# Decayed linear-attention mixer: two heads' key-value products in one full-width matmul, and a transposed output path for the sample group

**Profiler page.** One profiled execution on the slowest core, in us unless ns is written; L12 is line 12 of the kernel. 1 busy time (PEld: TensorE's weight loads), 2 busy tenths in 40 slices (PEclk: granted clock), 3 DMA queues, 4 the chain that ended last, 5 costly groups with the idle time before them and its releaser, 6 DMA issues. The chain is left out here.

```text
span 2879.3 us, 55037 instructions
## 1 busy us (share of the span) xinstructions
PE 2598.7 (90%) x21400; PEld 1536.3 (53%) x21400; DVE 1361.7 (47%) x3074; ACT 930.4 (32%) x2709; POOL 768.7 (27%) x845
## 2 busy tenths in 40 slices
PE   7989999997599997698999999984899999999997
PEld 2334444444356542343444444453778787878783
DVE  3220313110377853694462635543566666666635
ACT  2532323222111110443231222214545454545431
POOL 1330101000311110354010000002664646565531
PEclk9899999999699997799999999996999999999977
DMA  7341212011664442454111111116322222222212
GB/s 265 114 141 43 88 37 77 30 66 59 180 223 156 147 135 88 111 157 125 52 60 55 62 63 45 56 36 175 98 83 76 83 75 83 77 80 87 56 38 73
DMA packets 264269, 270.37 MB, mean 94 GB/s; under 512 B 32126, under 2 KB 199438, under 8 KB 264015
## 3 DMA queue, kind: packets, MB, share of 16 engines
q1 hardware_dynamic: 185948, 219.50, 23.6%
q10 hardware_dynamic: 78112, 47.87, 6.1%
HBM read 179.96 MB, written 87.36 MB: 93 GB/s over the span
## 5 line engine op out<-in xcount | busy, mean ns | idle before, releaser
L518 PE MATMUL inc_b<-inc_h,inc_w_hi 128*128 128x512 bf16 (+3 forms) x1920 | 484.1, 347 | 26.2 <-DVE inc_h L462 15.6
L518 PE MATMUL inab_b<-inab_wt,inab_h 128*128 128x512 f16 (+1 forms) x1632 | 361.2, 384 | 13.0 <-POOL inab_wt L498 13.0
L518 PE MATMUL inc_b<-inc_h,inc_w_lo 128*128 128x512 bf16 (+1 forms) x960 | 314.5, 346 | 0.0
L518 PEld LDWEIGHTS inc_b<-inc_h,inc_w_hi 128*128 128x128 f16 x1920 | 169.8, 99 | 211.3 <-DVE inc_h L462 16.3
L518 PEld LDWEIGHTS inab_b<-inab_wt,inab_h 128*128 128x128 bf16 (+3 forms) x1632 | 162.2, 100 | 210.1 <-issue 25.4
L518 PE MATMUL inc_b<-inc_w_hi,inc_h 128*128 128x512 f16 (+3 forms) x816 | 176.2, 313 | 15.0 <-POOL inc_w_lo L498 14.3
L518 PE MATMUL inab_b<-inab_h,inab_wc_hi 128*128 128x512 bf16 (+3 forms) x720 | 181.0, 346 | 8.9 <-DVE inab_h L462 8.0
L1770 DVE SCALAR_TENSOR_TENSOR inc_acc<-inc_ub,inc_taps,inc_acc 128x512 f32<-128x512 f32 (+1 forms) x240 | 167.5, 698 | 8.6
L1685 ACT ACTIVATE inc_ub<-inc_b 128x512 f32<-128x512 f32 x96 | 57.3, 597 | 312.7 <-PE inc_b L518 312.7
L518 PEld LDWEIGHTS inc_b<-inc_h,inc_w_lo 128*128 128x128 f16 x960 | 93.7, 99 | 92.8 <-issue 3.8
L768 ACT ACTIVATE inab_vz<-inab_b 128x512 f32<-128x512 f32 (+1 forms) x68 | 40.6, 597 | 288.2 <-PE inab_b L518 284.5
(11 more groups left out here) (403 smaller groups left out, 5428.2 us busy)
## 6 DMA issues: line engine op xcount, KB each, us to landing
tmp_qkv<-inc_so SPq DMA_DIRECT2D x96, 256.0 KB, 2.0
mixc_qkv<-tmp_qkv SPq DMA_DIRECT2D x15, 1536.0 KB, 7.7
inc_stage<-in_w_in_c ACTq DMA_DIRECT2D x32, 512.0 KB, 4.6
inab_wt<-in_w_ada SPq DMA_DIRECT2D x6, 2048.0 KB, 10.7
inab_stage<-in_w_in_ab ACTq DMA_DIRECT2D x24, 512.0 KB, 4.3
mixab_cw<-in_w_ada ACTq DMA_DIRECT2D x6, 2048.0 KB, 8.7
inab_x<-in_x_prompt SPq DMA_DIRECT2D x16, 512.0 KB, 5.0
tmp_v<-inab_vz SPq DMA_DIRECT2D x32, 256.0 KB, 3.6
```

Of the source, the lines that this page charges most:

```text
L518: last = nc.tensor.matmul(dst, lhs(a, k), rhs(b, k), start=(k == 0 and i == 0), stop=(k == KT - 1 and i == len(PASSES) - 1))
```

**Timings so far.**

| measure | before |
|---|---|
| median of 3 runs (lowest to highest) | 2881.07 us (2878.12 to 2885.83) |
| profiled execution: own time / span | 2881.07 us / 2879.3 us |
| TensorE matmul busy | 2598.7 us (90%) |
| VectorE busy | 1361.7 us (47%) |
| ScalarE busy | 930.4 us (32%) |
| GpSimd busy | 768.7 us (27%) |
| TensorE busy in 860 to 1000 us (prompt tiles of this phase) | 136.91 of 140.00 us, clock 1.00 |
| VectorE busy in the same stretch | 112.15 of 140.00 us |

**Computes.**

```python
def chunked_gated_linear_attn(q, k, v, log_g, s0):
    # S_t = diag(exp(log_g_t)) S_{t-1} + k_t v_t^T  and  o_t = q_t^T S_t, in chunks
    ...
    o_intra = jnp.einsum('nbhij,nbhjv->nbhiv', scores, vc)
    def step(S, xs):
        q_d, k_o, v_c, bl = xs
        o_inter = jnp.einsum('bhik,bhkv->bhiv', q_d, S)
        S = S * jnp.exp(bl)[:, :, 0, :, None] + jnp.einsum('bhjk,bhjv->bhkv', k_o, v_c)
        return S, o_inter
    ...
# then: o is normalised per head, gated by silu(z), multiplied by w_out; y -> sandwich norm, gate, residual
```

**Modification.** The k^T v product of a pair becomes one matmul with all 128 key columns against the values of both heads, 256 columns; the blocks that mix two heads are computed and not read. The result of a prompt tile fills `kv0` and `kv1`, that of a sample pair four banks, and VectorE reads the wanted blocks with one addition for each half of the partitions and each bank. As `kv0` is now written by these products, the turn of the next tile's keys waits for the state update. For the sample tile the outputs are made transposed, with the sequence's state as weights and its 8 query columns as moving data; ScalarE copies and VectorE adds the two parts in `oi`, and TensorE turns them back. The mask of queries `qm` and its clearing go away.

```diff
@@
     rs = ph.sb("rs", [P, H])
     on = ph.sb("on", [P, H, DV])
     b_even, b_odd, o_even, o_odd, kv0, kv1, y0, y1 = ph.banks(["be", "bo", "oe", "oo", "kv0", "kv1", "y0", "y1"])
-    sbank, obank = (b_even, b_odd), (o_even, o_odd)
+    sbank, obank, kvbank = (b_even, b_odd), (o_even, o_odd), (kv0, kv1)
     s = ph.sem
     tab_in, gate_in, gn_in, oT_hi = s("tab_in"), s("gate_in"), s("gn_in"), s("oT_hi")
     tile_in = [s("tile_in0"), s("tile_in1")]
-    init, within = s("init"), s("within")
+    init, start = s("init"), s("start")
     turned, ktok_ready, scored, masked, s1_ready, o_done = s("k_turned"), s("ktok_ready"), s("scored"), s("masked"), s("s1_ready"), s("o_done")
     kv_done, state_ready = s("kv_done"), s("state_ready")
     var_ready, mean_eps, rs_ready, on_ready, o_turned, oT_ready = s("var_ready"), s("mean_eps"), s("rs_ready"), s("on_ready"), s("o_turned"), s("oT_ready")
@@
     Ss = [ph.sb(f"Ss{i}", [P, NSEQ, DV]) for i in range(PAIRS)]
     fin = Finish(nc, ph, (y0, y1), io["w_out_ab"], Ss, io["x1"], io["x1_s"])
     dec_s = ph.sb("dec_s", [P, PAIRS, NSEQ])
-    vm_room = [ph.sb(f"vm{i}", [P, PAIRS * 9 * NS]) for i in range(2)]
-    vm = [a[0:NS, 0:NSEQ * 2 * DV].rearrange("n (s d) -> n s d", s=NSEQ) for a in vm_room]
-
-    qm = vm_room[1][:].rearrange("p (g c) -> p g c", g=PAIRS)
-    qm_diag = vm_room[1][:].rearrange("p (g s c) -> p g s c", g=PAIRS, s=NSEQ)[:, :, :, 0:LSEQ]
+    vm = [ph.sb(f"vm{i}", [NS, NSEQ, 2 * DV]) for i in range(2)]
+    oi = ph.sb("oi", [P, H, NS])
 
     cT = ph.sb("cT", [P, KT, C9])
     cT_in, vm_ready = s("cT_in"), s("vm_ready")
@@
     gpre, gpost = ph.sb("gpre", [C9, D]), ph.sb("gpost", [C9, D])
     cond = Cond(nc, ph, 1, io, io["modT"], [a[:] for a in ring], mod[:], gpre[:], gpost[:], qk[1][:].rearrange("p g n -> p (g n)"),
                 z[1][0:NS].rearrange("p h d -> p (h d)"), cT, tv["ident"], tv["sel"], tv["sel_s"],
-                (kv1, kv1, y0, y1, y0, y1), o_even, (o_odd, y0, y1, o_even))
+                (kv1, o_odd, y0, y1, y0, y1), o_even, (o_odd, y0, y1, o_even))
     block = ph.block()
 
     def turned_o(i, n):
@@
         pool.memset(fin.mhalf[:], -0.5).then_inc(fin.half_set, 1)
         pool.memset(sc[0][:], 0.0)
         pool.memset(sc[1][:], 0.0)
-        pool.memset(vm_room[1][:], 0.0)
         pool.memset(S[:], 0.0).then_inc(init, 1)
         pool.wait_ge(fin.half_set, 1)
 
@@
         ktok_copy(nt, NS)
         cond.load(act, 4)
 
+        act.wait_ge(o_done, nt + 1)
+        oi4 = oi[:].rearrange("p (g e) n -> p g e n", e=2)
+        for e in range(2):
+            last = act.activation(oi4[:, :, e, :], sbank[e][:, 0:PAIRS * NS].rearrange("p (g n) -> p g n", n=NS), ACT.Copy)
+        last.then_inc(start, 1)
         cond.load(act, 5)
         oT_copy(nt, NS)
         cond.take(act)
@@
 
         def update(t, par):
             dve.wait_ge(kv_done, t + 1)
-            chain.link(dve.tensor_tensor(U[:], S1[:], kv1[:].rearrange("p (g d) -> p g d", g=PAIRS), ALU.add))
+            for e in range(2):
+                rows = slice(e * DKA, (e + 1) * DKA)
+                for i in range(2):
+                    kv = kvbank[i][:].rearrange("p (g e d) -> p g e d", g=2, e=2)[rows, :, e, :]
+                    last = dve.tensor_tensor(U[rows, 2 * i:2 * i + 2, :], S1[rows, 2 * i:2 * i + 2, :], kv, ALU.add)
+            chain.link(last)
             dve.tensor_tensor(S[:], U[:], bc(dec[par][:, 4:8].unsqueeze(2), [P, PAIRS, DV]), ALU.mult).then_inc(state_ready, 1)
 
         def oT_rest(t, n):
@@
                               bc(tv["seq"][0:NS, :].unsqueeze(2), [NS, NSEQ, 2 * DV]), ALU.mult).then_inc(vm_ready, 1)
 
         chain.turn(5 * nt)
-        dve.wait_ge(tile_in[0], 64 * (nt // 2 + 1))
-        dve.tensor_copy(qm_diag, qk[0][:, 0:PAIRS, 0:NS].rearrange("p g (s l) -> p g s l", l=LSEQ))
         dve.wait_ge(scored, nt + 1)
         dve.wait_ge(o_done, nt)
         for e in range(2):
@@
         last.then_inc(masked, 1)
         cond.add(dve, 1)
         by_sequence(0)
-        dve.wait_ge(o_done, nt + 1)
-        src = lambda h: head(obank, h)[0:NS]
+        by_sequence(1)
+        dve.wait_ge(start, 1)
+        chain.link(dve.tensor_tensor(oi[:], oi[:], obank[0][:].rearrange("p (h n) -> p h n", n=NS), ALU.add))
+        dve.sem_inc(s1_ready, 1)
+        dve.wait_ge(o_done, nt + 2)
+        src = lambda h: obank[1 - h // 4][0:NS, (h % 4) * DV:(h % 4 + 1) * DV]
         stats(nt, NS, src)
         norm_gate(nt, 0, NS, src)
         cond.add(dve, 2)
         oT_rest(nt, NS)
         cond.add(dve, 3)
-        by_sequence(1)
 
         dve.wait_ge(sm_in, 16 * PAIRS)
         for p in range(PAIRS):
             dve.wait_ge(kv_done, nt + p + 1)
-            for i, kv in enumerate((kv0, kv1)):
-                part = Ss[p][:, 4 * i:4 * i + 4, :]
-                last = dve.tensor_tensor(part, part, kv[:].rearrange("p (s d) -> p s d", s=4), ALU.add)
+            sv = [kv0, kv1, b_even, b_odd]
+            for i in range(4):
+                for e in range(2):
+                    rows = slice(e * DKA, (e + 1) * DKA)
+                    kv = sv[i][:].rearrange("p (s e d) -> p s e d", s=2, e=2)[rows, :, e, :]
+                    last = dve.tensor_tensor(Ss[p][rows, 2 * i:2 * i + 2, :], Ss[p][rows, 2 * i:2 * i + 2, :], kv, ALU.add)
             chain.link(last)
             dve.tensor_tensor(Ss[p][:], Ss[p][:], bc(dec_s[:, p, :].unsqueeze(2), [P, NSEQ, DV]), ALU.mult).then_inc(state_ready, 1)
             if p < 2:
@@
 
         def turn_k(t, par, half, n):
             pe.wait_ge(tile_in[par], 64 * (half + 1))
-            wait(pe, ktok_ready, t)
+            wait(pe, state_ready, t)
             for p in range(PAIRS):
                 last = nc.tensor.transpose(kv0[0:n, p * P:(p + 1) * P], qk[par][:, 4 + p, 0:n], ident)
             last.then_inc(turned, 1)
@@
 
         def key_values(t, par):
             pe.wait_ge(ktok_ready, t + 1)
-            wait(pe, state_ready, t)
             for p in range(PAIRS):
-                for e in range(2):
-                    rows = slice(e * DKA, (e + 1) * DKA)
-                    last = nc.tensor.matmul(kv1[rows, p * DV:(p + 1) * DV], ktok[:, p, rows], v[par][:, 2 * p + e, :], start=True, stop=True)
+                last = nc.tensor.matmul(kvbank[p // 2][:, (p % 2) * 256:(p % 2 + 1) * 256], ktok[:, p, :],
+                                        v[par][:, 2 * p:2 * p + 2, :], start=True, stop=True)
             last.then_inc(kv_done, 1)
 
         def turn_o(t, n):
@@
                 rows = slice(e * DKA, (e + 1) * DKA)
                 last = nc.tensor.matmul(sbank[e][0:NS, p * NS:(p + 1) * NS], q[rows, 4 + p, 0:NS], q[rows, p, 0:NS], start=True, stop=True)
         last.then_inc(scored, 1)
+        pe.wait_ge(on_ready, nt)
         cond.chunk(pe, 1)
         pe.wait_ge(masked, nt + 1)
         pe.wait_ge(sm_in, 16 * PAIRS)
-        pe.wait_ge(on_ready, nt)
-        dst = lambda e, p: obank[e][0:NS, p * P:(p + 1) * P]
         for p in range(PAIRS):
             for e in range(2):
-                last = nc.tensor.matmul(dst(e, p), sc[e][0:NS, p, 0:NS], v[0][0:NS, 2 * p + e, :], start=p == 0, stop=False)
-        last.then_inc(within, 1)
-        pe.wait_ge(within, 1)
-        for sq in range(NSEQ):
-            for p in range(PAIRS):
-                for e in range(2):
-                    rows = slice(e * DKA, (e + 1) * DKA)
-                    last = nc.tensor.matmul(dst(e, p), qm[rows, p, sq * NS:(sq + 1) * NS], Ss[p][rows, sq, :],
-                                            start=False, stop=sq == NSEQ - 1 and p == PAIRS - 1)
+                rows = slice(e * DKA, (e + 1) * DKA)
+                nc.tensor.matmul(obank[0][:, (2 * p + e) * NS:(2 * p + e + 1) * NS], v[0][0:NS, 2 * p + e, :], sc[e][0:NS, p, 0:NS],
+                                 start=True, stop=True)
+                for sq in range(NSEQ):
+                    last = nc.tensor.matmul(sbank[e][:, p * NS + sq * LSEQ:p * NS + (sq + 1) * LSEQ], Ss[p][rows, sq, :],
+                                            q[rows, p, sq * LSEQ:(sq + 1) * LSEQ], start=True, stop=True)
+        last.then_inc(o_done, 1)
+        pe.wait_ge(s1_ready, nt + 1)
+        for h in (4, 5, 6, 7, 0, 1, 2, 3):
+            last = nc.tensor.transpose(obank[1 - h // 4][0:NS, (h % 4) * DV:(h % 4 + 1) * DV], oi[:, h, :], ident)
         last.then_inc(o_done, 1)
         pe.wait_ge(fin.gated, nt)
         cond.chunk(pe, 2)
@@
         for p in range(PAIRS):
             pe.wait_ge(vm_ready, p + 1)
             pe.wait_ge(state_ready, nt + p)
-            for i, kv in enumerate((kv0, kv1)):
-                for e in range(2):
-                    rows = slice(e * DKA, (e + 1) * DKA)
-                    last = nc.tensor.matmul(kv[rows, :], ktok[0:NS, p, rows], vm[p % 2][:, 4 * i:4 * i + 4, e * DV:(e + 1) * DV], start=True, stop=True)
+            sv = [kv0, kv1, b_even, b_odd]
+            for i in range(4):
```

(1 more changed line is left out.)

**Effect.** Run time went up by 1.3%.

The changed kernel takes 2921.88 us (median of 4 runs, 2914.44 to 2927.62), the kernel before 2883.45 us in the same comparison: a ratio of 1.0129, 95% interval 1.0099 to 1.016. It is slower by some 38 us, more than the forecast of 25 us, and above its range.

A forecast was written before the change was run, and what follows sets the result against it. TensorE was taken to set the pace in the prompt tiles, busy 136.91 of 140.00 us. The sum was 2881 + 14 (prompt tiles) + 11 (sample tile: state products and way back) = 2906 us, range 2894 to 2918.

The forecast's parts named there:

- the price of the output products of the sample tile: Sample tile: 128 passes on 8 query columns cost 0.06 us each, about as much as the masked products.
- The way through copy, addition and turn back: Sample tile, behind the output products: adds some 3 to 4 us, an estimate, in which TensorE waits.
- The state products: Sample tile: eight passes take 1.93 us in pairs and about 3.4 us singly; four groups give +7 us.
- The prompt tiles: Turn of the keys waits for the state and starts about 1.0 us later; fourteen steady tiles give +14 us.

**Why the change is slower by more than was forecast.**

The three parts of the change, each put alone into the kernel before, cost 0.60% (transposed output path of the sample tile, 95% interval 0.39 to 0.82), 0.38% (prompt tiles, 0.25 to 0.50) and 0.28% (state products of the sample tile, 0.13 to 0.43), together 1.26%, where the whole costs 1.29% (0.99 to 1.60). In the phase, the stretches that a part touches grew by 13.0 + 3.4, 11.3 and 7.2 us, 34.9 us together, against 34.7 us for the whole phase after the change. This match is closer than the traces allow. Taken over the whole phase the three parts give 14.0, 8.0 and 6.7 us, 28.7 us together, because stretches that a part does not touch vary as well: the unchanged state products up to the projection took 30.3 us in the profile before and 28.3 to 29.2 us in five other profiles. So the parts account for the slowdown to within some 6 us, and a small further cause is not excluded.

**The step that failed: the price of the output products of the sample tile.** The forecast took 0.06 us for each of the 128 passes on 8 query columns, from turns on 9 columns in the trace before, and so no difference to the masked products that they replace. They took 21.4 us instead of 9.2 us, and this is the main cause of the miss, and the largest single part of the slowdown: 12.2 us where 0 was set. Three kernels that leave these products unchanged all took 9.2 us for them, so this difference does not lie in the variation between profiles. It has two parts.

- *A pass costs 0.11 us at the full clock, and the passes no longer run in pairs.* A kernel made for timing only, which streamed 64 columns instead of 8, left a pass at 0.11 us, so the streamed columns are not what it costs. The masked products took turns between the two halves of the partitions and ran two at a time, a pair every 0.11 us; the new ones go through all eight sequences of one head, then of the other. With the output path put alone into the kernel before, the products took 22.3 us and the kernel 2903.7 us; with the two heads of a pair in turn besides, 14.4 us and 2894.1 us. There a pass started every 0.055 us while the clock was 1.00, so the forecast's 0.06 us holds for passes that take turns, and not for the order that was chosen. The Trainium skill, "TensorE: Matmul & The Clock Gate", section "The mechanism" (packing), says that a weight load overlaps running matmuls only when it goes to another group of rows. By that rule the heads in turn overlap and the eight sequences of one head do not, and the traces agree, with 14.4 against 22.3 us. The Trainium skill, the same page, section "LDWEIGHTS (loading the stationary operand)", gives columns divided by 1.2 in ns, so an estimate of 107 ns for 128 columns. The 0.11 us agree with it at a granted clock of 1.00; the 0.06 us of the turns, which load 128 columns too, lie below it, and at 0.50 the pass took 0.21 us. Why the turns are cheaper stays open.
- *The granted clock fell from 1.00 to 0.50 during these products,* from 2.4 to 1.2 GHz. It did so with 8 columns, in a kernel that streamed 64 columns in each pass, and with the heads in turn on 8 columns; it stayed at 1.00 in a kernel with the heads in turn and 128 columns, and there the products took 9.2 us, as before the change. So with the pairing and the clock of the kernel before, the transposed products cost what the masked ones did. An estimate from the pace: 144 passes (128 with the states, 16 with the scores) at 0.107 us would be 15.4 us; the other 6 us of the 21.4 us are the low clock.

With the heads in turn, the kernels with 8 and with 128 streamed columns differ in nothing but what is streamed and where it is written, and only with 8 did the clock fall. What exactly in the passes lowers it stays open: the kernel with 64 columns, in which it fell too, differs from that with 128 in the order of the heads as well.

**The way through copy, addition and turn back came out in size, in part by luck.** The forecast said 3 to 4 us in which TensorE waits; the way took 3.5 us longer. But TensorE waited only 1.53 us of it, and the rest are its eight turns back, 1.84 us at a granted clock of 0.50. In the kernel with the heads in turn and 128 columns, where the clock stayed at 1.00, the whole way took 2.5 us.

**The state products were right in mechanism, and the 7 us in part luck.** The forecast said 7 us more for four groups at 3.4 us instead of 1.93 us, but these terms give 5.9 us (4 x 1.47). With the full-width state products alone the stretch got 7.2 us longer, in the whole change 7.9 us. Three groups took 3.6 us, 1.8 us more each; the last took 7.1 us instead of 3.6 us, as its clock is at 0.50 before and after the change, which the forecast left out; and the small products ahead of it were 1.0 us shorter. Before, the products of the two heads ran two at a time; one full-width matmul streams the values of both heads in one row, and half of what it computes is read by nobody.

**The prompt tiles were right in mechanism and about 2 us too dear.** The forecast had the turn of the keys start 1.0 us later in each tile, because its bank is now also written by the key-value products and it must wait for the state, and 14 us in sum. A steady tile went from 17.25 us to between 18.32 and 18.38 us, with TensorE waiting 0.49 us for the state in front of the turn. This is a little more than forecast, as the four additions took 1.52 us and not 4 x 0.34 us. Up to the output products it made 11.9 us, because fewer tiles paid for it than the fourteen of the forecast. From the addition of the fifth tile to that of the last, eleven tiles took 201.9 us instead of 189.8 us; up to the addition of the fifth tile the kernel after took 123.1 us and the kernel before 123.6 us. The first tiles, which wait for weights and tables anyway, hide it; TensorE's wait ahead of its first turn of outputs, for example, fell from 14.6 us to 8.4 us.

**Outside the phase** the medians leave about 4 us (38.4 - 34.7). The first phase, which the change does not reach, varied by nearly 10 us between profiles, and the time behind the phase by 7 us (1742 to 1749 us in eight profiles), so nothing is read into them.

**What to carry to other kernels.**

Before small matmuls that run side by side are merged into one full-width matmul, add up the columns that follow one another: here the merge nearly doubled the time (1.09 to 1.99 us a prompt tile, 1.9 to 3.6 us a sample pair), and the lower number of instructions gave nothing back. When a product is turned around so that the large operand becomes the weights, price a pass by rows of passes with the same weights in the same order (0.11 us here, 0.055 us with the halves in turn) and not by its few streamed columns, keep the order that lets passes on different halves of the partitions alternate, and look at the granted clock of that stretch. A buffer that gets a second use brings its waits along: read from the trace when the new releaser ends, since that, and not the longer matmul, set the pace of the tile: TensorE was through with the longer products and stood idle 0.49 us before the state came.

**What the runs showed of the hardware that was not expected.**

- Float32 product passes with weights of 64 rows and 128 columns, all on the same half of the partitions, followed one another at 0.11 us with 8 and with 64 streamed columns alike, at the full clock; with the two halves in turn they followed one another at 0.055 us; turns with 128 weight columns and 9 streamed columns at 0.06 us.
- In the kernel after the change TensorE was busy without a gap (4.34 of 4.34 us, then 17.00 of 17.00 us), and yet the granted clock went from 1.00 to 0.50. With the two heads in turn and 8 streamed columns it fell as well; with 128 columns in the same number of passes it stayed at 1.00, and the stretch was shorter, 9.2 us against 14.4 us.
